# Loading each weight unit of a fused transformer block in two halves, and refilling a buffer half by half

## What was changed

Each unit is loaded by two transfers, each of 128 rows of 4 KB, with a semaphore for each half of each buffer. SyncE waits for a half buffer only until the matching half of the unit before is split. ScalarE waits for the half that it is about to copy. VectorE's and TensorE's waits stay as they are.

```diff
-        raw_landed = [sem(f"raw_landed{i}") for i in range(RAW)]
+        raw_landed = [[sem(f"raw_landed{i}_{h}") for h in range(2)] for i in range(RAW)]
...
             for n in range(B_END * UPB):
-                if n >= RAW:
-                    sp.wait_ge(lo_made, 2 * (n - RAW + 1))
-                sp.dma_start(raw[:, n % RAW, :], units[UPB * STREAM[n][0] + STREAM[n][1]]).then_inc(raw_landed[n % RAW], 16)
+                for h in range(2):
+                    if n >= RAW:
+                        sp.wait_ge(lo_made, 2 * (n - RAW) + h + 1)
+                    sp.dma_start(raw[:, n % RAW, h * HW:(h + 1) * HW],
+                                 units[UPB * STREAM[n][0] + STREAM[n][1]][:, h * HW:(h + 1) * HW]
+                                 ).then_inc(raw_landed[n % RAW][h], 16)
...
             def hi_half(u):
                 n = u // 2
-                act.wait_ge(raw_landed[n % RAW], 16 * (n // RAW + 1))
+                act.wait_ge(raw_landed[n % RAW][u % 2], 16 * (n // RAW + 1))
```

## What the kernel has to compute

```python
def hybrid_layer(x, ...):                      # x: 1 x 256 x 2048
    proj = rms_norm(x, norm1_w) @ w_in
    (q_m, k_m, v_m, o_m, i_m, f_m, q_a, k_a, v_a, g_m, g_a) = jnp.split(proj, cuts, axis=-1)
    qk = jax.nn.silu(causal_dwconv(jnp.concatenate([q_m, k_m], axis=-1), conv_w))
    hm = mlstm_mixer(qm, km, vm, i_m + b_igate, f_m + b_fgate)
    hm = rms_norm(hm, mlstm_norm_w).reshape(B, S, M_V) * jax.nn.sigmoid(o_m)
    ha = swa_sink_attention(qa, ka, va, sinks)
    y = jax.nn.sigmoid(g_m) * (hm @ w_proj_m) + jax.nn.sigmoid(g_a) * (ha @ w_proj_a)
    x = x + y @ w_out
    return x + peer(rms_norm(x, norm2_w), w_peer_q, sub_keys, expert_u, expert_v)

def peer(x, w_q, sub_keys, expert_u, expert_v):  # 8 heads, 128 x 128 keys, top 16
    ...
    u = expert_u[eb]
    act = jax.nn.gelu(jnp.einsum('thkd,td->thk', u, xb), approximate=False)
    return jnp.einsum('thk,thkd->td', gb * act, expert_v[eb])
```

## Where the time went without the edit

| | |
|---|---|
| time, median of 3 | 763.61 us (757.99 to 764.74) |
| profiled execution, span of the slowest core | 744.7 us (its own time stands in no row beside this span) |
| spans of the eight cores | 735.7 to 744.7 us |
| PE / DVE / ACT busy | 540.1 / 551.4 / 415.9 us |
| moved by the transfer engines | 243.55 MB, mean 327 GB/s |
| queue of SyncE (weights and inputs) | 24,272 packets, 175.38 MB |
| queue of GpSimd (gathers above all) | 9,456 packets, 67.72 MB |

### One profiled run, no edit

How to read it: one execution, slowest core, us unless ns; L and a number is a source line. 1 busy time by engine, 2 the same in 40 slices (tenths; PEclk the granted TensorE clock), 3 DMA queues, 4 the chain that set the end, 5 groups by cost and what they waited for, 6 DMA issues and landing times.

```text
span 744.7 us, 7289 instructions; the slowest of 8 cores (735.7 to 744.7 us)
## 1 busy us (share of the span) xinstructions
PE 540.1 (73%) x2458; PEld 338.8 (45%) x2458; DVE 551.4 (74%) x703; ACT 415.9 (56%) x550; POOL 102.8 (14%) x77
## 2 busy tenths in 40 slices
PE   0899899999889999999869977988560156300455
PEld 0467688778567666688735543444230000000000
DVE  1999897997979999899769977988887720377100
ACT  3788976877858888888768766867340000000000
POOL 1000000010100000000000000000388833224300
PEclk9999999999979999999869988989785555555555
DMA  8999999999999999999999999999599999999995
GB/s 253 338 327 336 340 345 339 334 342 338 339 336 307 333 341 331 342 333 338 330 343 339 336 343 341 338 339 331 194 316 345 335 341 345 330 333 334 334 334 211
DMA packets 33764, 243.55 MB, mean 327 GB/s; under 512 B 3832, under 2 KB 3848, under 8 KB 4192
## 3 DMA queue, kind: packets, MB, share of 16 engines
q1 hardware_dynamic: 24272, 175.38, 70.0%
q0 software_dynamic: 9456, 67.72, 27.0%
HBM read 242.82 MB, written 0.26 MB: 326 GB/s over the span
## 4 chain that ended last, share of the span: by engine, by line
PE 38%; DMA 30%; DVE 14%; POOL 6%; issue 6%; ACT 5%; SPq 0%; DVEq 0%; ACTq 0%; POOLq 0%
DMA raw<-in_units 9%; DVE wlo L908 8%; DMA gx<-in_expert_u,eidx 8%; DMA gx<-in_expert_v,eidx 7%; PE PS L647 6%; PE PS L648 5%; PE PS L657 4%; PE PS L658 4%; POOL raw L356 4%; DMA raw<-in_expert_v,eidx 4%; PE PS L746 3%; ACT whi L377 3%; POOL gx L356 2%; PE PS L642 2%; PE PS L653 2%
## 5 line engine op out<-in xcount | busy, mean ns | idle before, releaser
L908 DVE TENSOR_TENSOR wlo<-raw,whi 128x1024 fp32r<-128x1024 f32 x328 | 388.9, 1231 | 37.0 <-ACT whi L377 12.6
L377 ACT ACTIVATE whi<-raw 128x1024 fp32r<-128x1024 f32 x328 | 333.8, 1053 | 114.0 <-PE PS L658 35.7
L647 PE MATMUL PS<-whi,xt 128*128 128x512 f32 x288 | 123.7, 430 | 9.0 <-DVE wlo L908 7.8
L887 PE MATMUL PS<-raw,spread 128*32 128x512 f32 x168 | 39.8, 1039 | 116.3 <-DVE spread L1240 92.1
L648 PE MATMUL PS<-wlo,xt 128*128 128x512 f32 x288 | 116.9, 406 | 0.0
L887 PEld LDWEIGHTS PS<-raw,spread 128*32 128x32 f32 x168 | 4.2, 139 | 150.3 <-DVE spread L1240 94.7
L615 ACT ACTIVATE act_g<-act_u,stat 128x16 f32<-128x16 f32 x2 | 0.6, 308 | 127.2 <-DVE raw L1230 127.2
L647 PEld LDWEIGHTS PS<-whi,xt 128*128 128x128 f32 x288 | 56.9, 198 | 29.1 <-DVE wlo L908 12.0
L1230 DVE SCALAR_TENSOR_TENSOR raw<-raw,xw 128x2048 f32<-128x2048 f32 x22 | 50.2, 2292 | 14.9 <-DMA raw<-in_expert_u,eidx 14.8
L648 PEld LDWEIGHTS PS<-wlo,xt 128*128 128x128 f32 x288 | 56.8, 197 | 9.5
L1230 DVE SCALAR_TENSOR_TENSOR gx<-gx,xw 128x2048 f32<-128x2048 f32 x10 | 22.8, 2291 | 46.3 <-DMA gx<-in_expert_u,eidx 46.3
(11 more groups left out here) (244 smaller groups left out, 795.2 us busy)
## 6 DMA issues: line engine op xcount, KB each, us to landing
raw<-in_units SPq DMA_DIRECT2D x164, 1024.0 KB, 13.2
xs<-in_x_seq SPq DMA_DIRECT2D x2, 1024.0 KB, 11.3
xe<-in_x_near SPq DMA_DIRECT2D x1, 512.0 KB, 5.9
const<-in_consts SPq DMA_DIRECT2D x1, 504.0 KB, 14.2
raw<-in_expert_u,eidx POOLq DMA_INDIRECT x22, 28.2
raw<-in_expert_v,eidx POOLq DMA_INDIRECT x21, 28.7
x<-in_x_own POOLq DMA_DIRECT2D x1, 256.0 KB, 8.4
out<-out_sb SPq DMA_DIRECT2D x1, 256.0 KB, 2.0
```

What stands on the lines that cost most here:

```text
L377: act.activation(whi[:, u % HI, :], raw[:, n % RAW, (u % 2) * HW:(u % 2 + 1) * HW], ACT.Copy).then_inc(hi_made, 1)
L647: pe.matmul(PS[:, b % 2, :], x, vh, start=first, stop=False)
L887: mm = pe.matmul(PS[OWN * j:OWN * (j + 1), 0, :], spread[:, a, k, :], gather_buf[m % NB][:, j * BLK:(j + 1) * BLK], start=False, stop=(a = ...
L908: dve.tensor_tensor(wlo[:, u % LO, :], raw[:, n % RAW, (u % 2) * HW:(u % 2 + 1) * HW], whi[:, u % HI, :].bitcast(F32), ALU.subtract).then_ ...
```

## Timing with the edit

The kernel now needs 2.2% more time.

The changed kernel took 774.61 us (median of 4, 768.96 to 777.22) beside 762.20 us (median of 4, 757.99 to 764.74) for the kernel before: a ratio of 1.0216, 95% interval 1.0163 to 1.0270. It is slower, by about 2.2%. Measured once more, beside the kernel before at 743.98 us, it took 760.78 us, a ratio of 1.0224 (1.0198 to 1.0250). In some executions the cores of one half of the chip have a lower granted clock (0.73 against 0.82 in the profiled one of the first measurement) and take longer; the medians hold all executions and the ratios leave out those where this shows most, so a ratio need not be the quotient of the two times beside it.

A forecast was written before the change was run, and what follows sets the result against it. The prediction took the transfer engines, at share 1.00 in the weight stream, as the limit: 763.6 us minus about 1 for earlier asking, added issues free and packet effects plus or minus 1.5%, gave 762 us, between 752 and 776 us.

The forecast's parts named there:

- the stream is bound by the transfer engines: Weight stream, 50 to 520 us: engines at share 1.00, 335 to 338 GB/s; 164 units at 3.11 us take 510 us.
- The gathers behind it: Gathers after the weight stream, 560 to 744 us at share 0.96: claimed to be untouched by the change.
- asking earlier brings nothing: Weight stream: earlier refill and half-unit start bring no more bytes per microsecond; 0 to 2 us gain, at first and last unit.
- the 164 added issues are hidden: Queue's engine: 164 issues at 0.33 us, 54 us in all, fall into its 456.4 us wait for splits and cost nothing.
- the effect of the halved packets on the stream's rate: Weight stream: packets halve from 8 KB to 4 KB; effect can't be sized from the trace, put at plus or minus 1.5%.
- the chance of 0.58 for no change: Whole kernel: time within 1%, chance 0.58, against 0.20 for faster and 0.22 for slower by over 1%.
- The slower end that I priced: Weight stream at 300 GB/s, as at 10 to 14 us: 573 us instead of 510, kernel about 825 us.

## Review

### Why the prediction was wrong

**The main cause.** The weights come in packets of 4 KB instead of 8 KB, and in a stage where the transfer engines are always busy, two small packets that take longer than one large one lengthen the kernel. The gaps that the half units leave in memory add about as much again. With the small packets put alone into the kernel before (one transfer, one semaphore, late refill) it was slower by a ratio of 1.0129 (1.0105 to 1.0154), 1.3 of the 2.2% that the whole change costs. The mean of the eight cores' spans was 738.3 us before, 746.7 with small packets alone, 746.5 with everything of the change but the gaps, and 754.3 with the change: 8.4 us for the packets, 7.8 us for the gaps and none that shows for the second transfer. An undisturbed packet of 4 KB takes 159 ns and one of 8 KB 309 ns: 9 ns more for each of 20,992 rows, over 16 engines, is 11.8 us; by the mean packets (two at 196.5 ns against 387.3 ns) it is 7.5 us; by its ratio the run lost 9.6 us. That run's stream had 331 to 334 GB/s between 50 and 500 us on its cores, where the kernel before had 336 to 338.

**That the stream is bound by the transfer engines: right.** They had a share of 1.00 before and after, with TensorE, VectorE and ScalarE all idle part of the time; when the rate fell, the kernel got longer by about what the stream lost. The stream's 172 MB take 509 us at 338 GB/s and 518 us at 332, 9 us more, and small packets alone cost 9.6 us. The gathers behind it kept their rate within 1 to 2%: between 570 and 730 us the cores of the changed kernel had 332 to 337 GB/s in the first measurement and 339 to 341 in the second, and the cores of the kernel before 336 to 339.

**That asking earlier brings nothing: right as far as the runs tell.** I forecast 0 to 2 us of gain from the earlier refill and the earlier start on a half. With the late refill put back, all else as changed, the ratio was 1.0311 (1.0209 to 1.0413) against 1.0224 (1.0198 to 1.0250) with the early one; with the half units laid out without gaps it was 1.0148 (1.0049 to 1.0247) late and 1.0154 (1.0022 to 1.0287) early. By the mean of the cores' spans the late refill took 1.1 us more with gaps (755.4 against 754.3 us) and 1.6 us more without (748.1 against 746.5 us), but the single executions overlap. The early refill isn't what costs; a gain of the size that I forecast is not excluded, and not shown.

**That the 164 added issues are hidden: right.** The queue's engine still waited 329.8 us for free buffers, and with two transfers for each unit, without gaps, the cores took as long as with one transfer of the same packets (746.5 against 746.7 us in the mean). The issues did get longer: in the change the median is 0.33 us on four of the eight cores and 0.34 to 0.54 us on the others, with single ones up to 5.2 us, against a median of 0.33 us before.

**The step that failed: the effect of the halved packets on the stream's rate.** I wrote that it can't be sized from the trace and put it at plus or minus 1.5%, so the sum held it at zero, with no reason for that centre. Small packets alone measured +1.3%, and with the gaps, which are told below, the whole came to +2.2%. The effect of the packets has a sign, and the sign could be read: the kernel before loads its constants in 128 packets of 4,032 bytes, most of which took 156 ns in its own records, while a packet of 8,192 bytes took 309 ns. Scaled by size, 156 ns is 317 ns for 8 KB, so 8 ns more, and 8 x 20,992 / 16 = 10.5 us. With that term the sum would have been about 773 us, beside 774.61 us measured; that it comes so close is partly luck, since 774.61 us also contains the gaps, below. The measured time lay within the range of 752 to 776 us; the likeliest time, 762 us, and the chance of 0.58 for no change were what was wrong. The slower end that I priced, the whole stream at 300 GB/s and the kernel at 825 us, was read from a stretch of 4 us during the start of one core; in the same stretch the other cores had 289 to 353 GB/s. Its 63 us more for the stream are over six times what small packets cost (9.6 us). With small packets throughout the stream, one core had 301 GB/s in that stretch and 328 to 335 GB/s in the stages from 50 us on, so it told of the start and not of packets.

In the Trainium skill, "DMA: Bandwidth & Descriptors", section "Why small descriptors are slow (HBM only)", a fixed overhead of about 3 cycles is given for each packet beside one cycle for 32 bytes. By that a row would cost 262 cycles in two packets and 259 in one, 1.2% more, an estimate of 6 us for a stream of 510 us. The traces agree in kind, but show 2.9% for undisturbed packets (318 ns against 309 ns) and 1.5% for the mean ones (393.0 ns against 387.3 ns); the measurement decides.

**What I didn't think of: the gaps.** Each transfer of the change reads 4 KB and skips 4 KB, and the sum had no term for it. With each half unit laid out without gaps, and packets, transfers, semaphores and early refill as in the change, the ratio was 1.0154 (1.0022 to 1.0287) instead of 1.0224. The interval is wide, but the mean of the cores' spans is not: 744.3 to 749.7 us in four executions without gaps, 753.8 to 755.1 us in four with them, which makes 7.8 us. With the late refill it is 7.3 us. ScalarE's wait for weights fell from 62.1 us on one core to 27.0 us on one without gaps, and the queue's packets took 529.0 us an engine in the mean of the cores instead of 534.9; small packets alone took 528.5. So the rest of the loss belongs to the gaps, and the second transfer has no part in it that shows. In one profiled execution of each, two thirds of it come early: when a fifth of the queue's bytes had landed, the change was 3.9 us behind the layout without gaps, and 5.9 us at the end of the stream. One transfer that took 4 KB and skipped 4 KB lost far more, a ratio of 1.1033, and rows of 8 KB with gaps of 8 KB lost nothing in the stream (337 to 339 GB/s on six cores). Why gaps cost with pieces of 4 KB stays open.

### What to carry to other kernels

In a stage that kept the transfer engines at share 1.00, asking earlier had next to nothing to give (a microsecond or two at most), and smaller packets had 8 us to take. So look first at how many packets a change makes, and price the packet from the trace's own undisturbed ones, small and large. If halves are wanted for other reasons, let each transfer read memory without gaps; here that kept half of the loss away. And when the slowest core is too noisy to tell two kernels apart, look at the mean of all cores' spans.

### What the runs showed of the hardware that was not expected

- Two transfers of 64 partitions each, with rows of 8 KB, in place of one of 128 partitions: 907.82 us against 745.92 us, with the engines at full share and 244 to 284 GB/s between 50 and 500 us. It is the largest effect of all, and its cause was not tested.
- One transfer that takes 4 KB and skips 4 KB: 289 to 305 GB/s and a ratio of 1.1033, while taking 8 KB and skipping 8 KB kept 337 to 339 GB/s on the six cores with a granted clock of 0.83 to 0.85. In the Trainium skill, "DMA: Bandwidth & Descriptors", section "Latency and other measured facts", copies from HBM to HBM slow down at some large row pitches, with HBM channel aliasing as an inference. The runs agree that the addresses alone can slow a stream (the change and its layout without gaps differ in nothing else, by 7.8 us); the pitches here are far smaller than the ones given there, and no run shows the mechanism.
- The same kernel before took 762.20 us in the first measurement and 743.98 to 745.92 us in the three later ones, a difference as large as the whole effect of this change: only ratios within one measurement mean anything here. What made the first one slower is not shown.
